# A two-group mixer layer: the attention half of the mixed rows kept feature-major

## The chip, the cores and the metric

One Trainium2 chip, one core. The time is device time in microseconds (us), median of the runs shown. Engines: PE is TensorE (matrix products and turns), DVE is VectorE, ACT is ScalarE, POOL is GpSimd, SP is SyncE, which here only issues transfers.

## The reference, cut to what matters

Two layers, each over 1024 prompt rows and 64 sample rows, all float32. In a layer:

```
h = rms_norm(x) * (1 + scale) + shift
q_a, k_a, v_a, gate_a, ..., gate_b = split(h @ w_in)
# 8 query heads of 64 in 2 groups of 4; each query sees its 256 best keys
p   = softmax(masked logits);  o_a = p @ v_a           # 512 features
o_b = retention(q_b, k_b, v_b)                         # 512 features
mixed = concat(o_a * silu(gate_a), groupnorm(o_b) * silu(gate_b))
x = x + gate * rms_norm(mixed @ w_out)
```

## The kernel before

**Tiles and steps.** Rows are cut into 9 tiles of 128 (eight of the prompt, tile 8 for the sample). A layer is a sequence of steps, one for each pair of a column chunk and a tile, the tile running fastest: one index chunk, four retention chunks, the gate chunk, two attention chunks (one for each key/value group of four heads) and two output chunks, `OUT0` and `OUT1`. Two layers make 180 steps. Every engine walks the same list of steps `i`, each in four quarters `q`; the order of its instructions is written out by hand, and semaphores join the engines. In step `i` PE projects step `i + 1` (two of the eight slices of 128 features in each quarter; three products for a slice, since weights and rows are split into a high and a low part) and in between does the attention work of the steps just behind.

**Stationary and moving operands.** For a projection the rows must lie feature-major (features on partitions, tokens along the free side): `h_hi` holds the high parts, `h_lo` the low parts, a slice of 128 features each in `h_hi[:, k, tile]`. Before the output chunks the mixed rows are written over the tiles of `h_hi` and `h_lo`.

**Attention output.** The slots `EXP_SLOT` to `BACK_SLOT` say how many quarters after an attention step's first quarter its parts run. ACT takes the exponentials (line 1419) and leaves a sum for each row and head in `row_sum`. PE turns the probabilities, ACT copies them to `probsT`, and `weigh_values` (slot 7) multiplies: its result in `out_bank` is feature-major, 128 partitions (two heads of 64 features) by two heads of 128 tokens. ACT copies it to `out_T` (`copy_out`, slot 8, line 1394). PE turns `out_T` back to token-major in two turns of 128x128 (`turn_back`, slot 9). DVE (`finish_attention`, slot 9) takes the reciprocals of the row sums (line 1943), multiplies the turned output by them (line 1949), and then by the gate (line 1956). SP stores the result (line 922) to the DRAM tensor `mixed_dram`, attention half first, retention half behind it.

**Mixed rows.** For a tile `t`, SP loads both halves (`mixed[0]` and `mixed[1]`, line 945) four steps ahead of its `OUT0` step. Three steps ahead, in the last quarter, PE turns the two halves, four turns of 128x128 each, into two of the banks `turn0` and `turn1` (the halves are the units `("mix", l, t, u)`); ACT copies the high parts to `h_hi` (line 1498); at the end of the step DVE subtracts for the low parts (`lower_mixed`, line 1984). PE waits at the start of quarters 0 and 2 of the tile's `OUT0` projection for the banks to be taken. The steps in which this is done are those of the second attention chunk's tiles 6 to 8 and of `OUT0`'s tiles 0 to 5; attention work runs on in them up to `OUT0`'s tile 2.

**The ring of turn banks.** All turns into `turn0` and `turn1` use them by turns, in the order of `plan_units`: a turn waits until the one two places before it has been taken out by ACT or DVE.

**SP's queue.** SP works in order: in a step it issues weight loads (line 806 for `w_out`), stores of keys and values, the attention store of the step three behind (line 922), the load of a gate tile to `gate_in` (line 935), and last the mixed loads; a wait there holds all that is behind it.

Of the kernel before, what the change touches and what calls it, by code (L numbers as in the profile page):

```python
# [28 lines left out]
ALU = mybir.AluOpType  # L29
# [210 lines left out]
EXP_SLOT, TURN_SLOT, VALUE_SLOT, COPY_SLOT, BACK_SLOT = 1, 3, 7, 8, 9  # L240
# [79 lines left out]
def plan_units():  # L320
# [4 lines left out]
    for i in range(-1, STEPS + 2):  # L325
        j = i - 1
        for q in range(QUARTERS):
            if q == group_quarter(i) and 0 <= i < STEPS and ada_group(i) is not None:
                turns.append(("ada", ada_group(i)))
            if q == QUARTERS - 1 and mixed_turn(i):  # L330
                turns += [("mix", *mixed_turn(i), u) for u in (0, 1)]
# [127 lines left out]
def build(nc, x_prompt, x_sample, cache_k_a, cache_v_a, cache_kidx_a, state_s_b, c_prompt, c_sample,  # L459
# [4 lines left out]
    with ExitStack() as ctx:  # L464
# [7 lines left out]
        mixed_dram = nc.dram_tensor("mixed_dram", (NT, P, D), F32, kind="Internal").ap()  # L472
# [168 lines left out]
        att_ready = sem("att_ready")  # L641
# [130 lines left out]
        def _(sp):  # L772
# [75 lines left out]
            for i in range(-1, STEPS + 2):  # L848
# [57 lines left out]
                if roots_ret(i - 1) is not None:  # L906
# [3 lines left out]
                    a = 512 + P * (c - RET0)  # L910
                    ret_stores.add(sp.dma_start(mixed_dram[t - 2:t + 1, :, a:a + P].rearrange("t p n -> p t n"),
# [5 lines left out]
                if kind(i - 3) == "att":  # L917
                    l, c, t = lct(i - 3)
                    n = ATT[i - 3]
                    sp.wait_ge(att_ready, n + 1)  # L920
                    a = 256 * (c - ATT0)
                    att_stores[n % 2].add(sp.dma_start(mixed_dram[t, :, a:a + 256], att_out[:, n % 2, :]))
                if kind(i - 1) == "att":
# [6 lines left out]
                    if t + NT * (c - ATT0) >= 2:  # L930
                        sp.wait_ge(att_ready, n - 1)
# [5 lines left out]
                if 0 <= g < STEPS and lct(g)[1] == OUT0:  # L937
# [4 lines left out]
                    for u in (0, 1):  # L942
                        if t:
                            turns.wait_full(sp, ("mix", l, t - 1, u))
                        sp.dma_start(mixed[u], mixed_dram[t, :, u * 512:(u + 1) * 512]).then_inc(mixed_landed[u], 16)
# [32 lines left out]
        def _(pe):  # L978
# [20 lines left out]
            def project(g, quarter):  # L999
# [5 lines left out]
                if quarter % 2 == 0 and c == OUT0:  # L1005
                    turns.wait_taken(pe, ("mix", l, t, quarter // 2))
# [72 lines left out]
            def turn_back(g):  # L1079

                pe.wait_ge(out_taken, out_ordinal(g) + 1)
                turn(("o", g), [out_T[:, b * P:(b + 1) * P] for b in (0, 1)])
# [95 lines left out]
            for i in range(-1, STEPS + 2):  # L1178
                for q in range(QUARTERS):
# [18 lines left out]
                    if q == QUARTERS - 1 and mixed_turn(i):  # L1198
                        l, t = mixed_turn(i)
                        for u in (0, 1):  # L1200
                            pe.wait_ge(mixed_landed[u], 16 * (l * NT + t + 1))
                            turn(("mix", l, t, u), [mixed[u][:, b * P:(b + 1) * P] for b in range(4)])
# [22 lines left out]
        def _(act):  # L1225
# [152 lines left out]
            def take_probs(n):  # L1378
                g, h = head(n)
                for p, (a, m) in enumerate(att_parts(g)):  # L1380
# [5 lines left out]
                    turns.take(nc.scalar.activation(probsT[2 * (u % 2) + h // 2][:, h % 2, 0:m], turns.bank(key)[:, 0:m],  # L1386
                                                    ACT.Copy), key)

            def copy_out(g):

                act.wait_ge(pv_done, PART_AT[g, len(att_parts(g)) - 1] + 1)
                if ATT[g]:
                    turns.wait_full(act, ("o", ATT_STEPS[ATT[g] - 1]))
                nc.scalar.activation(out_T[:], out_bank[:, 0:256], ACT.Copy).then_inc(out_taken, 1)

            def middle(g, q):
# [16 lines left out]
                if n is not None:  # L1413
# [3 lines left out]
                    if ATT[g] >= 3 and h == 0:  # L1417
                        act.wait_ge(att_ready, ATT[g] - 2)
# [789 lines left out]
```

## Time and profile before

| | |
|---|---|
| median of 3 runs | 1425.72 us (1425.26 to 1426.28) |
| the profiled execution | 1425.64 us, span 1423.8 us |
| PE busy | 1376.7 us (97%) |
| weight loads of PE (PEld) | 1044.2 us (73%) |
| DVE busy | 1011.4 us (71%) |
| ACT busy | 783.8 us (55%) |
| POOL busy | 403.7 us (28%) |
| granted TensorE clock, mean | 0.995 of full |

The span is the time from the first to the last instruction of one execution; the execution's own time also holds what lies around it. A busy share is a mean over stages that have different limits. Matrix products overlap in the array, so the durations of PE rows add up to more than the time they take: what a group costs is the time from its start to the start of what follows. Layer 0 ends near 700 us, and layer 1 repeats it about 680 us later.

### The profile page before, as it was taken

To read this page: it belongs to the slowest core of one execution; us is meant where nothing else is said; L and a number is where in the kernel's file an instruction comes from. 1 tells how busy PE (TensorE), PEld (TensorE's weight loads), DVE (VectorE), ACT (ScalarE), POOL (GpSimd) and SP (SyncE) were. 2 spreads that over 40 slices of the span, in tenths; PEclk is the share of its full clock that TensorE was granted. 3 is DMA by queue.
4 is the path that set the end of the run, shared out by engine and by line. 5 is a ranking of instruction groups with operands and counts; after the bars stand their busy time and mean duration, and the time that the engine had idled before them with its cause. 6 is when DMAs were issued, how large, how long until landed. Compare 5 with 4: busy or idle time off the path is not lost.

```text
span 1423.8 us, 25667 instructions
## 1 busy us (share of the span) xinstructions
PE 1376.7 (97%) x8215; PEld 1044.2 (73%) x8215; DVE 1011.4 (71%) x2991; ACT 783.8 (55%) x1916; POOL 403.7 (28%) x382
## 2 busy tenths in 40 slices
PE   6999999999999999999999999999999999999997
PEld 2765777788887677668877577877888766766886
DVE  0787899999996646542398789999999755564225
ACT  2555666666326666664454566666632566666432
POOL 3741333444431011001287124443343100100100
PEclk9999999999999999999999999999999999999999
DMA  9743343302232112223252111211222211221325
GB/s 309 236 132 111 91 126 111 84 23 60 58 92 66 43 40 70 79 69 106 91 184 66 41 32 47 57 39 44 62 58 82 73 31 50 72 66 61 118 75 178
DMA packets 125196, 122.14 MB, mean 86 GB/s; under 512 B 33256, under 2 KB 94024, under 8 KB 125064
## 3 DMA queue, kind: packets, MB, share of 16 engines
q1 hardware_dynamic: 124608, 120.36, 28.1%
q8 instruction: 69, 1.13, 0.3%
q14 instruction: 63, 0.52, 0.1%
q10 hardware_dynamic: 456, 0.13, 0.0%
HBM read 93.55 MB, written 26.90 MB: 85 GB/s over the span
## 4 chain that ended last, share of the span: by engine, by line
PE 55%; DVE 33%; issue 5%; DMA 3%; POOL 2%; ACT 1%; DVEq 0%; ACTq 0%; SPq 0%; POOLq 0%
DVE U L1785 11%; PE proj L1017 10%; PE proj L1018 10%; PE turn L996 9%; PE proj L1020 9%; PE logit L1046 7%; PE out_bank L1074 5%; PE spare L1046 2%; DVE turned L1740 2%; DVE by_cos_sin L1725 2%; DVE by_cos_sin L1723 2%; DVE probsT_more L1858 2%; DVE probsT_more L1862 1%; POOL h_lo L1563 1%; PE spare L982 1%
## 5 line engine op out<-in xcount | busy, mean ns | idle before, releaser
L1017 PE MATMUL proj<-w_hi,h_hi 128*128 128x512 f32 (+2 forms) x1440 | 575.4, 400 | 3.0 <-POOL h_lo L1563 2.2
L1018 PE MATMUL proj<-w_lo,h_hi 128*128 128x512 f32 (+2 forms) x1440 | 536.0, 372 | 0.0
L1020 PE MATMUL proj<-w_hi,h_lo 128*128 128x512 f32 (+2 forms) x1280 | 478.0, 373 | 0.0
L1557 POOL TENSOR_TENSOR w_lo<-w_raw,w_hi 128x512 fp32r<-128x512 f32 (+2 forms) x160 | 201.5, 1260 | 738.4 <-ACT w_hi L1263 738.1
L1017 PEld LDWEIGHTS proj<-w_hi,h_hi 128*128 128x128 f32 x1440 | 272.7, 189 | 54.9 <-issue 17.9
L1018 PEld LDWEIGHTS proj<-w_lo,h_hi 128*128 128x128 f32 x1440 | 272.9, 189 | 31.1
L1020 PEld LDWEIGHTS proj<-w_hi,h_lo 128*128 128x128 f32 x1280 | 240.9, 188 | 37.1
L1785 DVE TENSOR_SCALAR_CACHE_REDUCE U<-score,cand 128x384 bf16<-128x384 f32 x310 | 222.9, 751 | 2.4 <-DVE cand L1802 0.3
L1046 PE MATMUL logit<-keys,queries 64*64 64x512 f32 (+4 forms) x908 | 130.8, 516 | 2.4 <-ACT U L1406 1.6
L1386 ACT ACTIVATE probsT_more<-turn 128x512 f32<-128x512 f32 (+3 forms) x156 | 76.1, 490 | 93.2 <-PE turn L996 92.9
L996 PEld LDWEIGHTS turn<-ident,U 128*128 128x128 f32 x604 | 68.5, 140 | 55.7 <-issue 39.7
L996 PE MATMUL turn<-ident,U 128*128 128x128 f32 x604 | 97.7, 282 | 4.5 <-ACT probsT_more L1386 2.6
L1263 ACT ACTIVATE w_hi<-w_raw 128x512 fp32r<-128x512 f32 (+2 forms) x160 | 95.0, 595 | 11.6 <-DMA w_raw<-in_w_in_dram 11.6
L1419 ACT ACTIVATE U<-U,neg_max 128x384 f32<-128x384 f32 (+7 forms) x108 | 81.6, 755 | 22.9 <-DVE neg_max L1936 22.4
L1573 POOL TENSOR_TENSOR rstd<-means,minus_half 128x3 f32<-128x3 f32 (+2 forms) x42 | 32.1, 765 | 215.1 <-DVE means L1913 148.2
L1438 ACT ACTIVATE U<-score,cand 128x896 bf16<-128x896 f32 x62 | 64.6, 1043 | 33.5 <-DVE cand L1823 33.5
L1740 DVE TENSOR_TENSOR turned<-by_cos_sin 128x256 f32<-128x256 f32 (+1 forms) x126 | 73.8, 586 | 9.6
L1723 DVE TENSOR_TENSOR by_cos_sin<-rows,cos_b 128x256 f32<-128x256 f32 (+1 forms) x108 | 52.1, 483 | 35.9 <-ACT rows L1319 33.1
L1074 PE MATMUL out_bank<-probsT_more,U 128*64 128x256 f32 x468 | 75.2, 385 | 0.0
L1931 DVE CUSTOM_DVE_ANT_0 U<-logit,score 128x512 f32<-128x512 f32 (+3 forms) x71 | 41.1, 584 | 46.8 <-PE logit L1046 46.7
L1438 ACT ACTIVATE probsT_more<-score,cand 128x1024 bf16<-128x1024 f32 x62 | 70.4, 1136 | 0.0
L1584 POOL TENSOR_SCALAR U<-U,probs_last,rstd 128x128 f32<-128x128 f32 x72 | 64.3, 902 | 0.0
(203 smaller groups left out, 2064.3 us busy)
## 6 DMA issues: line engine op xcount, KB each, us to landing
w_raw<-in_w_in_dram SPq DMA_DIRECT2D x80, 256.0 KB, 3.3
probsT_more<-in_w_ada_dram SPq DMA_DIRECT2D x64, 256.0 KB, 3.8
score<-mixed_dram SPq DMA_DIRECT2D x36, 256.0 KB, 3.1
score<-in_w_ada_dram SPq DMA_DIRECT2D x32, 256.0 KB, 5.0
w_raw<-in_w_out_dram SPq DMA_DIRECT2D x32, 256.0 KB, 3.5
U<-in_x_prompt_dram SPq DMA_DIRECT2D x12, 512.0 KB, 4.2
mixed_dram<-U SPq DMA_DIRECT2D x24, 192.0 KB, 2.1
gates_dram<-U SPq DMA_DIRECT2D x18, 256.0 KB, 2.0
```

The source lines that it names most:

```text
L996: ins = nc.tensor.transpose(ring.bank(key)[:, n * P:(n + 1) * P], piece, ident[:])
L1017: nc.tensor.matmul(out, h_hi[:, k, tile], hi, start=(k == 0), stop=False)
L1018: ins = nc.tensor.matmul(out, h_hi[:, k, tile], lo, start=False, stop=(t == SAMPLE and k == KT - 1))
L1020: ins = nc.tensor.matmul(out, h_lo[:, k, tile], hi, start=False, stop=(k == KT - 1))
L1046: ins = nc.tensor.matmul(ring.bank(key)[out_, 0:m], queries[rows_, HILO[g] % 2, h // 2, out_], keys[rows_, k0 + a:k0 + a + m], start=True, ...
L1074: ins = nc.tensor.matmul(out_bank[HD * pair:HD * pair + HD, 0:256], v, probsT[part + pair][:, :, b * P:(b + 1) * P], start=(kb == 0), stop ...
L1263: nc.scalar.activation(w_hi[:, s % WS, 0:w], w_raw[:, n % RAWS, 0:w], ACT.Copy).then_inc(w_hi_ready, 1)
L1419: nc.scalar.activation(probs[n % 4][:, 0:w], probs[n % 4][:, 0:w], ACT.Exp, bias=neg_max[:, n % 4:n % 4 + 1], scale=ATT_SCALE, accum_out=r ...
L1438: nc.scalar.activation(tested[n % 2][:, 0:valid_keys(t)], scores(t)[:, 0:valid_keys(t)], ACT.Sign, bias=cand[:, col:col + 1].bitcast(F32) ...
L1557: nc.gpsimd.tensor_tensor(w_lo[:, s % WS, 0:w], w_raw[:, n % RAWS, 0:w], w_hi[:, s % WS, 0:w].bitcast(F32), ALU.subtract).then_inc(w_lo_re ...
L1740: signal(nc.vector.tensor_tensor(turned[:, ro % 2, 0:w], by_cos[:, 0:w], by_sin[:, 0:w], ALU.add), rope_done, ro + 1)
L1785: ins = nc.vector.tensor_scalar(found[:, n % 2, 0:valid_keys(t)], s, cand[:, j:j + 1].bitcast(F32) if b else 0.0, extra(t), ALU.is_ge, ALU ...
```

## The change

The order of the product is turned round. The gate, token-major as loaded, is multiplied in its place by the reciprocal row sums (`scale_gate`, a new part at slot 6), and PE turns this scaled gate instead of the attention output. `finish_attention` multiplies the turned gate by `out_T`, so the output stays feature-major. The heads are laid into `probsT` in another order, so that the partitions of `out_bank` match those of the turned gate. The output is stored to `att_dram` as it lies and loaded as it lies: `mixed[0]` holds four slices of features, ready for `h_hi`. The units `("mix", l, t, 0)` are gone from the ring; ACT copies the high part of that half straight from `mixed[0]`, DVE subtracts straight from it, and a semaphore `mix_low_ready` tells PE and SP. The retention half goes as before, through `ret_dram`.

```diff
@@ -237,7 +237,7 @@
-EXP_SLOT, TURN_SLOT, VALUE_SLOT, COPY_SLOT, BACK_SLOT = 1, 3, 7, 8, 9
+EXP_SLOT, TURN_SLOT, GATE_SLOT, VALUE_SLOT, COPY_SLOT, BACK_SLOT = 1, 3, 6, 7, 8, 9
@@ -328,7 +328,7 @@
             if q == QUARTERS - 1 and mixed_turn(i):
-                turns += [("mix", *mixed_turn(i), u) for u in (0, 1)]
+                turns.append(("mix", *mixed_turn(i), 1))
             logits += [("l", j, h, p) for h, p in dots_at(i, q)]
...
@@ -917,9 +919,9 @@
                     n = ATT[i - 3]
-                    sp.wait_ge(att_ready, n + 1)
+                    turns.wait_taken(sp, ("o", i - 3))
                     a = 256 * (c - ATT0)
-                    att_stores[n % 2].add(sp.dma_start(mixed_dram[t, :, a:a + 256], att_out[:, n % 2, :]))
+                    att_stores[n % 2].add(sp.dma_start(att_dram[t, :, a:a + 256], att_out[:, n % 2, :]))
                 if kind(i - 1) == "att":
@@ -928,7 +930,7 @@
                     if t + NT * (c - ATT0) >= 2:
-                        sp.wait_ge(att_ready, n - 1)
+                        turns.wait_full(sp, ("o", ATT_STEPS[n - 2]))
                     else:
@@ -939,10 +941,12 @@
                         st.wait(sp)
-                    for u in (0, 1):
-                        if t:
-                            turns.wait_full(sp, ("mix", l, t - 1, u))
-                        sp.dma_start(mixed[u], mixed_dram[t, :, u * 512:(u + 1) * 512]).then_inc(mixed_landed[u], 16)
+                    if t:
+                        sp.wait_ge(mix_low_ready, l * NT + t)
+                    sp.dma_start(mixed[0], att_dram[t]).then_inc(mixed_landed[0], 16)
+                    if t:
+                        turns.wait_full(sp, ("mix", l, t - 1, 1))
+                    sp.dma_start(mixed[1], ret_dram[t]).then_inc(mixed_landed[1], 16)
                 if kind(i) == "out" and lct(i)[1] == OUT1:
@@ -1002,8 +1006,10 @@
                     pe.wait_ge(h_lo_ready, hidden_half(l, t, quarter // 2) + 1)
-                if quarter % 2 == 0 and c == OUT0:
-                    turns.wait_taken(pe, ("mix", l, t, quarter // 2))
+                if quarter == 0 and c == OUT0:
+                    pe.wait_ge(mix_low_ready, l * NT + t + 1)
+                if quarter == 2 and c == OUT0:
+                    turns.wait_taken(pe, ("mix", l, t, 1))
                 if quarter == 0:
@@ -1078,8 +1084,9 @@
-                pe.wait_ge(out_taken, out_ordinal(g) + 1)
-                turn(("o", g), [out_T[:, b * P:(b + 1) * P] for b in (0, 1)])
+                n = ATT[g]
+                pe.wait_ge(gate_scaled, n + 1)
+                turn(("o", g), [gate_in[:, n % 2, b * P:(b + 1) * P] for b in (0, 1)])
@@ -1197,9 +1204,8 @@
                         l, t = mixed_turn(i)
-                        for u in (0, 1):
-                            pe.wait_ge(mixed_landed[u], 16 * (l * NT + t + 1))
-                            turn(("mix", l, t, u), [mixed[u][:, b * P:(b + 1) * P] for b in range(4)])
+                        pe.wait_ge(mixed_landed[1], 16 * (l * NT + t + 1))
+                        turn(("mix", l, t, 1), [mixed[1][:, b * P:(b + 1) * P] for b in range(4)])
                     middle(i - 1, q)
@@ -1383,14 +1389,14 @@
                         act.wait_ge(pv_done, u - 1)
-                    turns.take(nc.scalar.activation(probsT[2 * (u % 2) + h // 2][:, h % 2, 0:m], turns.bank(key)[:, 0:m],
+                    turns.take(nc.scalar.activation(probsT[2 * (u % 2) + h % 2][:, h // 2, 0:m], turns.bank(key)[:, 0:m],
                                                     ACT.Copy), key)
             def copy_out(g):
                 act.wait_ge(pv_done, PART_AT[g, len(att_parts(g)) - 1] + 1)
                 if ATT[g]:
-                    turns.wait_full(act, ("o", ATT_STEPS[ATT[g] - 1]))
+                    turns.wait_taken(act, ("o", ATT_STEPS[ATT[g] - 1]))
                 nc.scalar.activation(out_T[:], out_bank[:, 0:256], ACT.Copy).then_inc(out_taken, 1)
...
@@ -1492,11 +1498,12 @@
                         act.wait_ge(proj_done, step_of(l, OUT0 - 1, t) + 1)
-                        for u in (0, 1):
-                            key = ("mix", l, t, u)
-                            turns.wait_full(act, key)
-                            nc.scalar.activation(high_half(t, u), by_slice(turns.bank(key)[:], t),
-                                                 ACT.Copy).then_inc(mix_hi_ready, 1)
+                        act.wait_ge(mixed_landed[0], 16 * (l * NT + t + 1))
+                        nc.scalar.activation(high_half(t, 0), by_slice(mixed[0], t), ACT.Copy).then_inc(mix_hi_ready, 1)
+                        key = ("mix", l, t, 1)
+                        turns.wait_full(act, key)
+                        nc.scalar.activation(high_half(t, 1), by_slice(turns.bank(key)[:], t),
+                                             ACT.Copy).then_inc(mix_hi_ready, 1)
                     middle(i - 1, q)
...
@@ -1936,24 +1943,26 @@
-            def finish_attention(g):
+            def scale_gate(g):
                 n = ATT[g]
                 dve.wait_ge(probs_ready, (n + 1) * GROUP)
                 do(nc.vector.reciprocal(inv_sum[:], row_sum[:, n % 3, :]))
+                dve.wait_ge(gate_landed[n % 2], 16 * (n // 2 + 1))
                 fence()
+                gate = gate_in[:, n % 2, :].rearrange("p (h e) -> p h e", e=HD)
+                signal(nc.vector.tensor_tensor(gate, gate, inv_sum[:].unsqueeze(2).to_broadcast([P, GROUP, HD]), ALU.mult),
+                       gate_scaled, n + 1)
+
+            def finish_attention(g):
+
+                n = ATT[g]
+                dve.wait_ge(out_taken, out_ordinal(g) + 1)
                 turns.wait_full(dve, ("o", g))
                 if n >= 2:
                     dve.wait_ge(att_stored[n % 2], 16 * (n // 2))
-                dst = att_out[:, n % 2, :]
-                take(turns, nc.vector.tensor_tensor(
-                    dst.rearrange("p (r c e) -> p c r e", r=2, e=HD),
-                    turns.bank(("o", g))[:, 0:256].rearrange("p (c r e) -> p c r e", r=2, e=HD),
-                    inv_sum[:].rearrange("p (r c) -> p c r", r=2).unsqueeze(3).to_broadcast([P, 2, 2, HD]), ALU.mult),
-                     ("o", g))
-                dve.wait_ge(gate_landed[n % 2], 16 * (n // 2 + 1))
-                fence()
-                signal(nc.vector.tensor_tensor(dst, dst, gate_in[:, n % 2, :], ALU.mult), att_ready, n + 1)
+                take(turns, nc.vector.tensor_tensor(att_out[:, n % 2, :], turns.bank(("o", g))[:, 0:256], out_T,
+                                                    ALU.mult), ("o", g))
@@ -1978,11 +1987,13 @@
-                for u in (0, 1):
-                    key = ("mix", l, t, u)
-                    dve.wait_ge(mix_hi_ready, hidden_half(l, t, u) + 1)
-                    take(turns, nc.vector.tensor_tensor(low_half(t, u), by_slice(turns.bank(key)[:], t),
-                                                        high_half(t, u).bitcast(F32), ALU.subtract), key)
+                dve.wait_ge(mix_hi_ready, hidden_half(l, t, 0) + 1)
+                signal(nc.vector.tensor_tensor(low_half(t, 0), by_slice(mixed[0], t), high_half(t, 0).bitcast(F32),
+                                               ALU.subtract), mix_low_ready, l * NT + t + 1)
+                key = ("mix", l, t, 1)
+                dve.wait_ge(mix_hi_ready, hidden_half(l, t, 1) + 1)
+                take(turns, nc.vector.tensor_tensor(low_half(t, 1), by_slice(turns.bank(key)[:], t),
+                                                    high_half(t, 1).bitcast(F32), ALU.subtract), key)
@@ -2120,6 +2131,8 @@
                         row_maxima(j, q)
+                    if att_step(i, q, GATE_SLOT) is not None:
+                        scale_gate(att_step(i, q, GATE_SLOT))
                     if att_step(i, q, BACK_SLOT) is not None:
```

## Rows read from the trace of the kernel before

**Rows 1.** The page's chain that ended last: share of the span by engine.

```profile
PE 55%; DVE 33%; issue 5%; DMA 3%; POOL 2%; ACT 1%; DVEq 0%; ACTq 0%; SPq 0%; POOLq 0%
```

**Rows 2.** One stretch: start:end, length, then busy us per engine, clock, DMA.

```profile
586.00:656.00 70.00, 68.98 (x478) 47.50 (x477) 30.77 (x94) 43.28 (x98) 5.20 (x4) 1.00 0.24 76
```

**Rows 3.** Timeline of PE, attention over: start, length, engine, line, op, tile, count.

```profile
655.58 1.03 PE L996 MATMUL turn<-ident,score 128*128 128x128 f32 x8
656.37 0.48 PE L1017 MATMUL proj<-w_hi,h_hi 128*128 128x512 f32 x1
```

**Rows 4.** Timeline of PE: mixed turns beside attention, and what follows each.

```profile
586.42 1.23 PE L996 MATMUL turn<-ident,score 128*128 128x128 f32 x8
587.58 0.43 PE L1046 MATMUL logit<-keys,queries 64*64 64x256 f32 x2
...
601.14 1.06 PE L996 MATMUL turn<-ident,score 128*128 128x128 f32 x8 [0.35 <-ACT keys L1367]
602.13 0.88 PE L1046 MATMUL logit<-keys,queries 64*64 64x384 f32 x8
...
618.41 1.31 PE L996 MATMUL turn<-ident,score 128*128 128x128 f32 x8
619.65 0.65 PE L1046 MATMUL spare<-keys,queries 64*64 64x512 f32 x2
...
647.33 1.04 PE L996 MATMUL turn<-ident,score 128*128 128x128 f32 x8
648.30 1.52 PE L1074 MATMUL out_bank<-probsT_more,U 128*64 128x256 f32 x12
```

**Rows 5.** Timeline of PE, groups of four turns, and what follows.

```profile
445.39 0.60 PE L996 MATMUL turn<-ident,U 128*128 128x128 f32 x4
445.75 0.42 PE L1017 MATMUL proj<-w_hi,h_hi 128*128 128x384 f32 x1
...
632.40 0.60 PE L996 MATMUL turn<-ident,probs_last 128*128 128x128 f32 x4
632.92 0.88 PE L1046 MATMUL logit<-keys,queries 64*64 64x384 f32 x8
```

**Rows 6.** Timeline of PE, last tile of the layer.

```profile
674.61 1.04 PE L996 MATMUL turn<-ident,score 128*128 128x128 f32 x8
676.29 1.06 PE L996 MATMUL turn<-ident,post_gate 128*128 128x128 f32 x8 [0.65 <-DVE h_hi L1984]
```

**Rows 7.** Line 996, instructions by tile: count, ns min/median/max, first and last start.

```profile
L996 PE MATMUL turn<-ident,score x144: 270/272/302, 586.4 to 1355.5; 128*128 128x128 f32 x144
```

**Rows 8.** Chain of waits, 692 to 700 us: start, length, what.

```profile
692.58 0.24 PE proj L1020
...
698.78 4.54 DMA U<-in_x_prompt_dram
```

**Rows 9.** Page, DMA issues: count, KB each, us to landing.

```profile
w_raw<-in_w_out_dram SPq DMA_DIRECT2D x32, 256.0 KB, 3.5
```

**Rows 10.** Timeline of SP and ACT: an output weight load and its use.

```profile
657.81 0.43 SPq L806 DMA_DIRECT2D w_raw<-in_w_out_dram  x1
...
664.63 0.65 ACT L1263 ACTIVATE w_hi<-w_raw 128x512 fp32r<-128x512 f32 x1
```

**Rows 11.** Lines 1943 and 1956, instructions by tile.

```profile
L1943 DVE RECIPROCAL inv_sum<-row_sum x36: 165/168/171, 446.0 to 1330.0; 128x4 f32<-128x4 f32 x36
...
L1956 DVE TENSOR_TENSOR score<-score x36: 424/425/427, 446.7 to 1333.7; 128x256 f32<-128x256 f32 x36
```

**Rows 12.** Timeline of DVE, the fourth quarter of a step; idle before in brackets.

```profile
483.47 0.48 DVE L1931 CUSTOM_DVE_ANT_0 U<-logit,score,row_max 128x256 f32<-128x256 f32 x1 [0.92 <-PE logit L1046]
```

**Rows 13.** Timeline of POOL and DVE: a 64-column sum beside GpSimd, and alone.

```profile
436.08 1.13 POOL L1557 TENSOR_TENSOR w_lo<-w_raw,w_hi 128x384 fp32r<-128x384 f32 x1 [4.99 <-ACT w_hi L1263]
...
436.48 0.81 DVE L1738 TENSOR_TENSOR turned<-by_cos_sin 128x64 f32<-128x64 f32 x1
...
451.77 0.23 DVE L1738 TENSOR_TENSOR turned<-by_cos_sin 128x64 f32<-128x64 f32 x1
```

More of the change, by code:

```diff
@@ L469, in sem @@
             return ctx.enter_context(nc.semaphore(name))
-        mixed_dram = nc.dram_tensor("mixed_dram", (NT, P, D), F32, kind="Internal").ap()
+        ret_dram = nc.dram_tensor("ret_dram", (NT, P, 512), F32, kind="Internal").ap()
+        att_dram = nc.dram_tensor("att_dram", (NT, P, 512), F32, kind="Internal").ap()
         gates_dram = nc.dram_tensor("gates_dram", (NT, P, 512), F32, kind="Internal").ap()
@@ L640, in build @@
         ret_out = sem("ret_out")
-        att_ready = sem("att_ready")
+        gate_scaled = sem("gate_scaled")
+        mix_low_ready = sem("mix_low_ready")
         y_squared = sem("y_squared")
@@ L909, in _ @@
                     o = RET[j] % 6 - 2
-                    a = 512 + P * (c - RET0)
-                    ret_stores.add(sp.dma_start(mixed_dram[t - 2:t + 1, :, a:a + P].rearrange("t p n -> p t n"),
+                    a = P * (c - RET0)
+                    ret_stores.add(sp.dma_start(ret_dram[t - 2:t + 1, :, a:a + P].rearrange("t p n -> p t n"),
                                                 o_raw[:, o:o + 3, :]))
@@ L1417, in middle @@
                     if ATT[g] >= 3 and h == 0:
-                        act.wait_ge(att_ready, ATT[g] - 2)
+                        act.wait_ge(gate_scaled, ATT[g] - 2)
                     nc.scalar.activation(probs[n % 4][:, 0:w], probs[n % 4][:, 0:w], ACT.Exp,
@@ L1534, in _ @@
                     if s == 0:
-                        act.wait_ge(att_ready, (l + 1) * NKV * NT)
+                        turns.wait_taken(act, ("o", ATT_STEPS[(l + 1) * NKV * NT - 1]))
                         act.wait_ge(att_stored[0], 16 * NT * (l + 1))
```

## The prediction

> **What bounds the kernel now.** I read the chain of waits first: the reader is to see that PE carries 55% of the span and DVE 33% [rows 1]. DVE's part lies in the search stages, which the change does not touch. Then the stretch in which the mixed rows are turned beside attention: PE is busy 68.98 of 70 us, DVE 30.77 and ACT 43.28 [rows 2]. So in the stretch where turns go away PE is the bound, and its order of work sets the time. In the timeline of PE after attention has ended, eight mixed turns start at 655.58 and the next projection at 656.37 with nothing idle between [rows 3]: the turns are paid in full.
>
> **What is removed: half of the mixed turns.** Nine tiles in each of two layers lose four turns of 128x128, 72 of the 144 [rows 7]. I price them by start to start, since their rows overlap.
>
> - Tiles 5, 6 and 7, turned between projections: eight turns cost 656.37 - 655.58 = 0.79 us [rows 3]; four such turns cost 445.75 - 445.39 = 0.36 us [rows 5]. Saved 0.43 each, 1.29 us.
> - Tiles 0, 1 and 2, turned ahead of logits: eight cost 1.16, 0.99 and 1.24 us [rows 4]; four cost 632.92 - 632.40 = 0.52 us [rows 5]. Saved 0.64, 0.47 and 0.72, together 1.83 us. That this is more than half has a reason: the second group of four now waits for the bank that the queries' turn has just filled, and the single group of the new kernel needs only the older bank. On tile 1 the first group itself waits 0.35 us for ACT to take the keys [rows 4]; the new single group stands in that very place of the ring, so that wait stays.
> - Tiles 3 and 4, ahead of the value products: eight cost 648.30 - 647.33 = 0.97 us [rows 4] on tile 4, and I take it for tile 3 too. Four cost 0.52, taken from the group ahead of logits [rows 5], which has a like change of stationary operand behind it. Saved 0.45 each, 0.90 us.
> - Tile 8, with the turns of the post gate behind it: these start 1.68 us after the mixed turns, 0.65 of it spent waiting for DVE to take a mixed bank [rows 6]. In the new kernel the first post-gate group finds a free bank and runs in that gap; the second waits for DVE to take the retention half, which by the same chain (four turns, one copy, one subtraction) comes at about 676.29. One group of four moves into the gap: saved 0.40 us (0.79 / 2).
>
> Sum for a layer: 1.29 + 1.83 + 0.90 + 0.40 = 4.42 us; for two, **8.8 us**. Ends for this term: at least 18 x 0.36 = 6.5 us, four turns at the price of the isolated group; at most half of the eight plus the whole waits, 18 x 0.72 = 13.0 us, the largest single case everywhere. I take 8.8, case by case.
>
> **What only changes its operand.** PE's two turns of `turn_back` take `gate_in` in place of `out_T`: two turns for two, cost 0. ACT's copy of the attention half reads SBUF in place of PSUM, and so does DVE's subtraction; both engines have over a third of the stretch free [rows 2], and their results are needed a full step later, at the tile's own `OUT0` projection. Cost taken 0, with 18 x 0.3 = 5 us as the far end, if a third of a microsecond of each came out on PE. `out_T` is now read by DVE, so `copy_out` waits for the bank taken instead of filled, but that is three quarters of a step before. The transfers carry the same bytes.
>
> **What is moved: the reciprocal and one product on DVE.** They go from slot 9 to slot 6. Their sizes are 0.168 and 0.425 us [rows 11], with the hand-overs 0.7 us. At slot 6 they run in the third quarter, behind its row maxima; queued behind them are the row maxima of the fourth, and behind these ACT's exponentials and PE's turns. In that place DVE idles for PE: the shortest such wait that I found for a long tile is 0.92 us [rows 12]. So 0.7 us is hidden, though not by much. At slot 9, where the same 0.7 us disappears, DVE mostly waits for PE as well, so nothing is gained. Net 0; bounds: -0.2 us on each of 36 steps (-7 us, if a logit bank comes free sooner) and the whole 0.7 exposed (+25 us, a rival below). The new wait for the gate tile at slot 6: it is issued in the second quarter of the step before, five quarters earlier; a transfer of like size lands in 3.5 us [rows 9], and the shortest step here is 655.58 - 647.33 = 8.3 us [rows 3, 4]. Hidden.
>
> **What is added on SP.** The load of `mixed[0]` for the next tile now waits until DVE has subtracted, not only until PE has turned. Behind it stand the load of `mixed[1]` and a load of `w_out`. Beside attention DVE does this last in its step, a few us after PE's turns, but from tile 0's turns to tile 1's it is 601.14 - 586.42 = 14.7 us [rows 4]. In the output steps the copy and subtraction of the attention half no longer wait for PE, so they come early in the step, and `mixed[1]` goes out when it goes now. The `w_out` load issued at 657.81 lands at 661.3 [rows 9, 10] and is used at 664.63 [rows 10]: 3.3 us of cover. Cost 0; if the cover is gone, each output step pays the excess.
>
> At this point the Trainium skill speaks against the change. The row: a 64-column sum on DVE takes 0.23 us alone, and 0.81 us when a GpSimd subtraction runs across it [rows 13]. The page "SBUF — State Buffer", section "SBUF: two separate sides", says that a VectorE instruction with two SBUF inputs and a GpSimd instruction that reads SBUF take an exclusive lock on shared ports, and the later one waits for the whole of the other. By that rule, and the trace agrees, the attention half's subtraction, which had one PSUM input, can now be held up by GpSimd's weight subtraction. By the one GpSimd row shown this is at most 1.13 us for a tile, inside the cover of 3.3 us; without the cover it would be 18 x 1.13 = 20 us.
>
> **Does the saving reach the end?** The stage after the output chunks is a chain that starts from PE's last product: 692.58 PE, then ACT, DVE, POOL and SP, and at 698.78 the load of the next rows [rows 8]. It has no clock of its own, so it starts 4.4 us sooner and passes this on to layer 1, whose DVE-bound search starts with it. I take it whole.
>
> **Sum.** The profiled execution took 1425.64 us with a span of 1423.8 us. 1425.64 - 8.8 = 1416.8; the median, 1425.72, stands 0.08 above it, so **1416.9 us**.
>
> **Rivals.**
>
> *The turns cost their full duration.* A turn's row lasts 0.272 us [rows 7]; 72 x 0.272 = 19.6 us, so 1406.1 us. Against it: eight took 0.79 us, 0.099 each [rows 3]. The Trainium skill, "TensorE: Matmul & The Clock Gate", section "Part 4: PE-mode transpose", gives about 275 ns for one in a kernel, and the trace agrees on the row's duration; by that figure for each turn it would be an estimate of 19.8 us. The start to start decides against it. Chance 2%.
>
> *More than the turns.* The shorter DVE work at slot 9 and the freer ring let attention steps close up by 0.1 us each, 36 x 0.1 = 3.6 us: 1413.3 us. For it: DVE's queue is shorter by 0.7 us where it is followed by row maxima. Against it: those mostly wait for PE's logits. Chance 6%.
>
> *Partly given back.* The wait on SP or the port lock costs about half of the gain, as 8 output steps with 0.5 us each, or one layer's gain is swallowed at its boundary: 1425.7 - 4.4 = 1421.3 us. For it: SP's order. Against it: the cover of 3.3 us. Chance 9%.
>
> *The saving stays local.* The turns go, but PE waits at their place for the same copies and exponentials as before: 1425.7 us, no change. For it: ACT is busy 43 of 70 us there [rows 2]. Against it: PE goes on without idling behind the turns [rows 3, 4]. Chance 5%.
>
> *Slower.* `scale_gate` at slot 6 becomes a wait: DVE delays the fourth quarter's row maxima, ACT's exponentials follow late, and PE waits for them at its next turns. It decides where DVE's idle time in that place is under 0.7 us; exposed in all 36 steps it is 36 x 0.7 = 25 us, 1416.9 + 25 = 1442 us; it has to be half exposed to outweigh the gain. For it: 0.92 us is a small margin, and a faster PE narrows it. Against it: all waits there are at or above it. Chance 5%.
>
> The forecast itself has the remaining 73%. The measurement of this kernel tells about 0.2% (2.9 us) from no change. Faster by more than that: forecast, full duration, more, and partly given back, 90%; within it 5%; slower 5%. The range 1412.5 to 1421.5 us takes in the second and third rival and leaves out about 12%.
>
> **What would show it.** Right: 72 fewer turns at line 996 in all; those out of the `score` tile stay at 144, since the scaled gate lies in it (72 for the mixed rows, 72 for `turn_back`), and those out of `U`, which holds `out_T`, fall by 72; 0.36 us from turns to projection on tiles 5 to 7; eight post-gate turns that no longer stand together behind one wait; the layer's last product 4.4 us earlier, and the same again in layer 1; DVE's reciprocal followed by a product ahead of the fourth quarter's row maxima with idle time still left there. Wrong: PE rows of line 996 that wait for exponentials longer than now; a wait of ACT for `w_raw` in the output steps; a stage other than the two with mixed turns that changes its length by more than 1 us.

## The result, and the profile after

The changed kernel takes 1416.34 us (median of 6 runs, 1415.57 to 1419.52) against 1425.01 us of the kernel before in the same comparison (1424.44 to 1426.28): ratio 0.9941, 95% interval 0.993 to 0.9951, 8.7 us faster. Forecast was 1416.9 us, 8.8 us faster.

From the page of the changed kernel: span, busy time and count of instructions by engine, and the chain that ended last. PE's busy time falls by 9.6 us, its count by 72; the chain's shares stay within a point of [rows 1]. DVE's busy time rises from 1011.4 to 1017.0 us; most of that is explained below under "The port".

```profile
span 1414.9 us, 25505 instructions
PE 1367.1 (97%) x8143; PEld 1033.5 (73%) x8143; DVE 1017.0 (72%) x2991; ACT 783.9 (55%) x1916; POOL 404.7 (29%) x382
...
PE 54%; DVE 34%; issue 5%; POOL 3%; DMA 2%; ACT 2%; DVEq 0%; ACTq 0%; SPq 0%; POOLq 0%
```

The stretch that answers to [rows 2], now 583 to 651 us: PE is still the engine that fills it.

```profile
583.00:651.00 68.00, 67.08 (x468) 45.40 (x466) 32.66 (x101) 45.87 (x103) 5.21 (x4) 1.00 0.25 78
```

The turns by tile (count, ns min/median/max). Turns out of `score` stay at 144, half of them now the gate's; those out of `U`, where `out_T` lies, went from 604 to 532. One turn lasts as long as in [rows 7].

```profile
L1000 PE MATMUL turn<-ident,U x532: 270/273/332, 114.8 to 1317.3; 128*128 128x128 f32 x178
...
L1000 PE MATMUL turn<-ident,score x144: 270/272/302, 445.7 to 1346.7; 128*128 128x128 f32 x144
```

PE's timeline around the mixed turns of tiles 1, 2, 4, 5 and 8, answering to [rows 3, 4 and 6] (start, length, what, count; idle before in brackets):

```profile
600.64 0.63 PE L1000 MATMUL turn<-ident,score 128*128 128x128 f32 x4 [0.34 <-ACT keys L1373]
601.20 0.88 PE L1052 MATMUL logit<-keys,queries 64*64 64x384 f32 x8
...
617.48 0.60 PE L1000 MATMUL turn<-ident,score 128*128 128x128 f32 x4
618.00 0.65 PE L1052 MATMUL spare<-keys,queries 64*64 64x512 f32 x2
...
645.25 0.60 PE L1000 MATMUL turn<-ident,score 128*128 128x128 f32 x4
645.78 1.52 PE L1080 MATMUL out_bank<-probsT_more,U 128*64 128x256 f32 x12
...
653.07 0.60 PE L1000 MATMUL turn<-ident,score 128*128 128x128 f32 x4
653.43 0.47 PE L1023 MATMUL proj<-w_hi,h_hi 128*128 128x512 f32 x1
...
670.83 0.60 PE L1000 MATMUL turn<-ident,score 128*128 128x128 f32 x4
671.26 0.60 PE L1000 MATMUL turn<-ident,post_gate 128*128 128x128 f32 x4
672.36 0.65 PE L1000 MATMUL turn<-ident,post_gate 128*128 128x128 f32 x4 [0.50 <-DVE h_hi L1995]
672.77 0.48 PE L1023 MATMUL proj<-w_hi,h_hi 128*128 128x512 f32 x1
```

Four turns ahead of logits take 0.56 and 0.52 us, ahead of value products 0.53, ahead of a projection 0.36. On tile 8 the first post-gate group runs at once and the second waits 0.50 us for DVE.

The clearest reading of where the time went is a table of the start of each step's first projection product, read from PE's timeline in both traces. The two traces differ by up to 0.15 us in the first steps and at one retention step, and by up to 1 us in the first steps of layer 1; elsewhere the differences move only where the change acts.

| step of layer 0 whose projection starts | before, us | after, us | difference | moved by (layer 1) |
|---|---|---|---|---|
| 2nd attention chunk, tile 7 | 576.72 | 576.83 | +0.11 | |
| tile 8 (behind mixed tile 0) | 591.29 | 590.78 | -0.51 | -0.62 (-0.63) |
| OUT0 tile 0 (mixed 1) | 606.43 | 605.51 | -0.92 | -0.41 (-0.42) |
| OUT0 tile 1 (mixed 2) | 624.69 | 623.04 | -1.65 | -0.73 (-0.71) |
| OUT0 tile 2 (mixed 3) | 640.48 | 638.41 | -2.07 | -0.42 (-0.43) |
| OUT0 tile 3 (mixed 4) | 649.75 | 647.23 | -2.52 | -0.45 (-0.44) |
| OUT0 tiles 4, 5, 6 (mixed 5 to 7) | 669.07 | 665.27 | -3.80 | -0.42, -0.42, -0.44 (-0.42, -0.43, -0.43) |
| OUT0 tile 7 (mixed 8, post gate) | 677.11 | 672.77 | -4.34 | -0.54 (-0.54) |

Layer 0 gives 4.45 us and layer 1 gives 4.45 us. Nothing in the attention steps before, where DVE's work was moved, changes its length by 0.1 us.

### The profile page after: what moved, and what is told of

Same layout as the page of the kernel before. It is cut to its first block, busy times and chain, and to the rows that moved or that the text cites. A ratio compares the mean times of both kernels' runs of the same rounds, so it can differ in the third digit from the quotient of the medians.

```text
span 1414.9 us, 25505 instructions
## 1 busy us (share of the span) xinstructions
PE 1367.1 (97%) x8143; PEld 1033.5 (73%) x8143; DVE 1017.0 (72%) x2991; ACT 783.9 (55%) x1916; POOL 404.7 (29%) x382
## 4 chain that ended last, share of the span: by engine, by line
PE 54%; DVE 34%; issue 5%; POOL 3%; DMA 2%; ACT 2%; DVEq 0%; ACTq 0%; SPq 0%; POOLq 0%
DVE U L1792 12%; PE proj L1023 10%; PE proj L1024 9%; PE proj L1026 9%; PE turn L1000 9%; PE logit L1052 7%; PE out_bank L1080 5%; PE spare L1052 2%; DVE turned L1747 2%; DVE by_cos_sin L1732 2%; DVE by_cos_sin L1730 2%; DVE probsT_more L1865 2%; DVE probsT_more L1869 1%; POOL h_lo L1570 1%; DVE U L1886 1%
## 5 line engine op out<-in xcount | busy, mean ns | idle before, releaser
L1000 PEld LDWEIGHTS turn<-ident,U 128*128 128x128 f32 x532 | 60.5, 140 | 52.5 <-issue 37.1
L1000 PE MATMUL turn<-ident,U 128*128 128x128 f32 x532 | 88.2, 282 | 2.7 <-DVE U L1981 1.7
```

The costliest lines, as they stand in the source:

```text
L1000: ins = nc.tensor.transpose(ring.bank(key)[:, n * P:(n + 1) * P], piece, ident[:])
```

## The experiments

Each ran beside the kernel before on the same chip. "Steps" means the table above, made for that kernel.

### 1. Four spare turns in the same bank

```diff
                 ring.wait_free(pe, key)
+                for n in range(spare_turns):          # 4 for ("mix", l, t, 1)
+                    nc.tensor.transpose(ring.bank(key)[:, n * P:(n + 1) * P], pieces[n], ident[:])
```

> The changed kernel, with four spare turns of 128x128 ahead of the four of each tile's retention half, into the same bank (their result is overwritten). PE has its old number of turns, but the ring of banks, ACT, DVE and SP are as in the changed kernel. Theory (PE's time in the turns is the gain): 3 x 0.43 + the turns ahead of logits and value products at 0.43 to 0.45 each = about 0.43 x 18 = 7.7 us of the 8.8 come back, so about 1424.0 us; the missing 1 us are the waits for the second bank on tiles 0 and 2 and at the post gate. Rival (the gain is in the bank waits and in what ACT and DVE need not wait for): under 3 us come back, about 1418 us.

Measured: 1425.23 us against 1425.73 us of the kernel before, ratio 0.9998 (0.9989 to 1.0007). Steps: each mixed tile costs 0.41 to 0.49 us more than in the changed kernel, 3.9 us a layer. Against the kernel before, 0.13, 0.28 and 0.12 us remain on mixed tiles 0, 2 and 8, 0.53 us a layer. PE's timeline of this kernel, mixed tile 6 (spare group, real group, projection):

```profile
661.08 0.60 PE L1000 MATMUL turn<-ident,score 128*128 128x128 f32 x4
661.51 0.60 PE L1002 MATMUL turn<-ident,score 128*128 128x128 f32 x4
661.87 0.47 PE L1025 MATMUL proj<-w_hi,h_hi 128*128 128x512 f32 x1
```

The two groups start 0.43 us apart and the projection 0.79 us behind the first, as in [rows 3]. So of the gain 7.8 us are PE's time in 72 turns, and 1.06 us are left for the second bank that PE had to wait for: in the trace of the kernel before the fifth turn starts 0.27 us behind the fourth on tile 0 and 0.36 us on tile 2, where it is 0.11 us without a wait, and on tile 8 there are the 0.65 us of [rows 6]. Counted by the medians 0.5 us are left instead of 1.06, inside the interval.

### 2. The attention half turned again, all else as changed

```diff
-                turns.append(("mix", *mixed_turn(i), 1))
+                turns += [("mix", *mixed_turn(i), u) for u in (0, 1)]
...
+                        for u in (0, 1):
+                            turn(("mix", l, t, u), [mixed[u][:, b * P:(b + 1) * P] for b in range(4)])
```

ACT, DVE and SP follow the turned banks again as before.

> The changed kernel, but the attention half is turned by PE again into its own bank, and ACT and DVE read it there, as before; the scaled gate, the product and the stores stay as changed (the attention half's values end up turned the wrong way, so the output is not the reference's). Theory (all of the gain is this half's turns and their place in the ring, the rest of the change is worth nothing): the kernel before's time, 1425.0 us within 0.5, and the same start of each output step as in the kernel before. Rival (the rearranged gate work earns or costs something): more than 1 us away from it.

Measured: 1425.32 against 1425.73 us, ratio 0.9996 (0.9987 to 1.0005). Steps: no attention or output step of either layer changes its length against the kernel before by 0.1 us. Turning the gate in place of the output, its new order of heads and its stores are worth nothing in time by themselves.

### 3. The kernel before, with only DVE's work moved

The edit, shortened:

```diff
+            def scale_gate(g):        # slot 6: reciprocal, gate *= reciprocal
...
             def finish_attention(g):  # slot 9: one product
-                    inv_sum[:].rearrange(...), ALU.mult), ("o", g))
-                signal(nc.vector.tensor_tensor(dst, dst, gate_in[:, n % 2, :], ALU.mult), att_ready, n + 1)
+                    gate_in[:, n % 2, :].rearrange(...), ALU.mult)
```

> The kernel before, with only the work on DVE moved: reciprocal and product of gate and reciprocals at slot 6, one product (turned output times scaled gate) at slot 9; PE still turns the output, both halves are loaded and turned as before. Theory (the DVE move is free both ways): 1425.0 us within 0.5, each projection step starting where it starts in the kernel before. Rival 1 (the 0.7 us at slot 6 reaches PE): up to +25 us if on all 36 steps, +3 us if only on the long tiles. Rival 2 (slot 9 was on the path): -3 us or more.

Measured: 1425.35 against 1425.73 us, ratio 0.9998 (0.9988 to 1.0008), and again no moved step in attention or output. The move is free both ways.

### 4. Two, four and six more products at slot 6

```diff
+                for _ in range(2):                    # 4 and 6 in the next two
+                    do(nc.vector.tensor_tensor(gate, gate, inv_sum..., ALU.mult))
+                    fence()
```

> The changed kernel, with the product of gate and reciprocals done three times in a row at slot 6 instead of once (the output is not the reference's): 2 x 0.53 = 1.06 us more on DVE in that place, where the trace of the changed kernel shows idle time of 0.30 to 0.44 us left on tiles 4 to 6. Theory A (DVE's idle time is all the cover there is): on long tiles 0.6 to 0.8 us of each is exposed, together 36 steps at 0.3 to 0.6, 10 to 20 us more, about 1430 us. Theory B (the row maxima have more slack of their own, since ACT's exponentials and PE's turns come quarters later): under 2 us more, at most 1418.5 us.

> The changed kernel, with the product of gate and reciprocals done five times at slot 6 (output not the reference's): 4 x 0.46 = 1.8 us more on DVE. Two more (0.9 us) cost nothing and six more (2.8 us) cost 30 us, most of it on the tiles of 6 to 8 key blocks. Theory (a threshold: up to some delay ACT's exponentials still come before PE's turns two quarters later, and past it each step pays all of the excess): six more exposed about 1.7 us on each of 7 to 9 steps a layer, so the threshold lies near 1.1 us more and four more cost 0.7 to 0.9 us on each of these, 10 to 16 us, about 1430 us. Rival (the cost grows from the first added instruction on, in proportion): 20 us, 1436 us.

> The changed kernel, with the product of gate and reciprocals done seven times at slot 6 (output not the reference's): about 6 x 0.46 = 2.8 us more on DVE there than in the changed kernel, 3.5 us with what is there. With two more nothing was lost, so the cover is more than DVE's own idle time. Theory (the row maxima are first needed by PE's turns two quarters later, with the value products between, so the cover is one quarter, 2 to 3 us, beyond the idle time): partly exposed, 0.3 to 1 us on about half of the 36 steps, 1422 to 1434 us. Rival (DVE's time there is never on PE's path): 1416.5 us as before.

Measured: two more 1416.7 us (ratio 0.9937, 0.9922 to 0.9952), nothing lost that the medians show; four more 1426.57 us (1.0006, 0.9997 to 1.0015), 9 to 10 us lost; six more 1446.19 us (1.0144, 1.013 to 1.0158), about 30 us lost. First DVE in the changed kernel in the place of [rows 12], where 0.30 us of idle time is left:

```profile
482.58 0.17 DVE L1950 RECIPROCAL inv_sum<-row_sum 128x4 f32<-128x4 f32 x1
482.86 0.42 DVE L1954 TENSOR_TENSOR score<-score,inv_sum 128x256 f32<-128x256 f32 x1
483.58 0.48 DVE L1938 CUSTOM_DVE_ANT_0 U<-logit,score,row_max 128x256 f32<-128x256 f32 x1 [0.30 <-PE logit L1052]
```

Then the same place with two more, and behind it ACT's exponential:

```profile
482.59 0.88 DVE L1955 TENSOR_TENSOR score<-score,inv_sum 128x256 f32<-128x256 f32 x2
483.51 0.42 DVE L1957 TENSOR_TENSOR score<-score,inv_sum 128x256 f32<-128x256 f32 x1
483.97 0.48 DVE L1938 CUSTOM_DVE_ANT_0 U<-logit,score,row_max 128x256 f32<-128x256 f32 x1
...
484.69 0.94 ACT L1425 ACTIVATE U<-U,neg_max 128x768 f32<-128x768 f32 x1 [1.81 <-DVE neg_max L1943]
```

DVE has no idle time left, and the exponential waits for it 1.81 us against 1.16 us in the changed kernel; yet the steps there are no longer than before. The one step that moves in each layer is that of mixed tile 0, by 0.22 us. My reading is that the exponential's result is wanted only by PE's turns two quarters later, with the value products between. With four more, three steps in a row pay 0.69 to 0.86 us in each layer, those whose projection starts are the first attention chunk's tile 8 and the second's tiles 0 and 1 (the attention work of the longest tiles stands there), and 1.84 us are lost ahead of the one where mixed tile 0 begins; together 4.3 us a layer. With six more, twelve steps of layer 0 pay 0.16 us or more, up to 3.68 us. PE's waits in the kernel with six more (total us, times, longest):

```profile
PE turn L1000 <- ACT U L1392: 10.2, 8, 1.6
...
PE turn L1000 <- DVE h_lo L1998: 7.0, 6, 2.0
...
PE turn L1000 <- ACT probsT_more L1392: 4.6, 8, 1.5
PE logit L1052 <- DVE row_max L1938: 4.1, 7, 1.1
```

In the changed kernel these four waits are 1.0, none, 1.6 and 0.3. The late results come in as waits for ACT's copies, for the bank of the mixed turn (`lower_mixed` stands behind it on DVE), and for logit banks. So almost all of the cost sets in between 0.9 and 1.8 us of added work. Theory A, that DVE's idle time is all the cover, is out with two more, where theory B's bound, 1418.5 us, held, and the rival of a cost in proportion, 1436 us, with four more. My prices were off all the same. For four more I had 10 to 16 us on 7 to 9 steps of a layer; it was four steps of a layer and 8.6 us in both layers. For six more I had at most 1434 us, and it took 1446 us: steps paid up to 3.68 us, where I had 1 us at most. Why the step of mixed tile 0 pays more than the 2.8 us of added work no run shows.

### 5. The gate scaled later

```diff
-EXP_SLOT, TURN_SLOT, GATE_SLOT, VALUE_SLOT, COPY_SLOT, BACK_SLOT = 1, 3, 6, 7, 8, 9
+EXP_SLOT, TURN_SLOT, GATE_SLOT, VALUE_SLOT, COPY_SLOT, BACK_SLOT = 1, 3, 8, 7, 8, 9
```

> The changed kernel with GATE_SLOT 8 for 6: reciprocal and product run one quarter ahead of PE's turn of the gate. Theory (DVE keeps up with PE, and the turn is issued 1.5 to 2 us after the quarter's row maxima): within 0.5 us of the changed kernel, 1416.5 us. Rival (the early slot is what makes the new order free): PE waits for DVE at the gate's turn, 36 x 0.3 us or more, 1427 us or more.

Measured: 1426.96 us, ratio 1.0011 (1.0001 to 1.002): the whole gain is lost again. Steps: 0.8 to 1.4 us on each of five steps of a layer, 5.2 us together, those whose projection starts are tiles 5 and 6 of the first attention chunk and 4 to 6 of the second. DVE and PE of this kernel at the first of them:

```profile
454.63 0.69 DVE L1938 CUSTOM_DVE_ANT_0 U<-logit,score 128x512 f32<-128x512 f32 x1 [0.92 <-PE logit L1052]
...
456.22 0.15 DVE L1943 TENSOR_SCALAR neg_max<-row_max 128x1 f32<-128x1 f32 x1
456.29 0.17 DVE L1950 RECIPROCAL inv_sum<-row_sum 128x4 f32<-128x4 f32 x1
456.56 0.42 DVE L1954 TENSOR_TENSOR score<-score,inv_sum 128x256 f32<-128x256 f32 x1
...
455.86 0.49 PE L1000 MATMUL turn<-ident,U 128*128 128x128 f32 x3
457.04 0.44 PE L1000 MATMUL turn<-ident,score 128*128 128x128 f32 x2 [0.69 <-DVE score L1954]
```

DVE comes to the reciprocal only when it has done the row maxima of that quarter, at 456.29, while PE has the turns of the probabilities behind it and waits 0.69 us for the scaled gate. DVE is not short of time: just before, it idled 0.92 us for PE's logits. It is the order of its queue that makes the gate late, since the row maxima that need those logits stand ahead of it. The theory behind this run, no loss, failed: I had taken the distance from the long tiles. The rival's total came true, but on ten steps with 0.8 to 1.4 us, not on 36 with 0.3.

> The changed kernel with GATE_SLOT 7 for 6. At slot 8 PE waited for DVE's product at the gate's turn on the steps of tiles 3 to 6, 0.8 to 1.4 us each, 10.4 us in all. Theory (one quarter of lead is enough to be done when PE comes to the turn, since a quarter lasts 1.5 us or more): 1416.4 us as with slot 6. Rival (the row maxima of the fourth quarter push it out as well): half of slot 8's loss, about 1421 us.

Measured with slot 7: 1420.16 us, ratio 0.996 (0.9946 to 0.9974), 3.4 us lost in the trace, and not on the steps that slot 8 hit: 0.62, 0.60 and 0.47 us on those of mixed tiles 0, 1 and 2. There the work stands on DVE right ahead of `lower_mixed`, and PE waits for the mixed bank, which it does not do in the changed kernel (PE's waits with slot 7: total us, times, longest):

```profile
PE turn L1000 <- DVE h_lo L1995: 2.7, 6, 0.6
```

My theory, no loss, failed here too. The total came near the rival's 1421 us, by another way than it said. Slot 6 is the one of the three with cover on both sides.

### 6. The other order of the two mixed loads

```diff
-                    if t:
-                        sp.wait_ge(mix_low_ready, l * NT + t)
-                    sp.dma_start(mixed[0], att_dram[t]).then_inc(mixed_landed[0], 16)
                     if t:
                         turns.wait_full(sp, ("mix", l, t - 1, 1))
                     sp.dma_start(mixed[1], ret_dram[t]).then_inc(mixed_landed[1], 16)
+                    if t:
+                        sp.wait_ge(mix_low_ready, l * NT + t)
+                    sp.dma_start(mixed[0], att_dram[t]).then_inc(mixed_landed[0], 16)
```

> The changed kernel with the two mixed loads in the other order: SP waits for PE's turn of the retention half first, then for DVE's subtraction of the attention half, so that the wait for DVE no longer stands ahead of the retention half's load. Theory (the wait that was added on SP costs nothing): 1416.5 us within 0.5, no step moved. Rival (the added wait delays the retention half or the weight load): 1 to 4 us faster.

Measured: 1416.02 us, ratio 0.9933 (0.9919 to 0.9946), which is the changed kernel's within the interval; no step in attention or output is moved. So the wait for DVE ahead of the retention half's load costs nothing. The load of `w_out` stands behind both waits in either order; for it the trace of the changed kernel decides, below.

### 7. The post gate's turns one step later

```diff
-    if (c, t) == (OUT0, 5):
+    if (c, t) == (OUT0, 6):
         return l, 0
-    if (c, t) == (OUT0, 6):
+    if (c, t) == (OUT0, 7):
         return l, 1
...
+                        if t == 7:     # ACT, ahead of the copy to y0 that overwrites mixed[0]
+                            act.wait_ge(mix_low_ready, (l + 1) * NT)
```

> The changed kernel with the two turns of the post gate one step later each (OUT0's tiles 6 and 7 in place of 5 and 6), and a wait of ACT for the last low part ahead of the output that overwrites the attention half. The turns then stand in steps without mixed turns. Theory (what is left of the wait for the bank at tile 8 is 0.50 us a layer, and it goes): two layers times 0.5 us, about 1 us under the changed kernel, 1415.4 us, shown by the step starts in the trace rather than by the median. Rival (the post gate's rows then come too late for the first residual of OUT1): 1 us or more slower.

Measured: 1415.29 us (1414.83 to 1415.67), ratio 0.9927 (0.9915 to 0.994). PE's timeline of this kernel:

```profile
669.96 0.60 PE L1000 MATMUL turn<-ident,score 128*128 128x128 f32 x4
670.31 0.48 PE L1023 MATMUL proj<-w_hi,h_hi 128*128 128x512 f32 x1
...
675.89 1.03 PE L1000 MATMUL turn<-ident,post_gate 128*128 128x128 f32 x8
676.68 0.47 PE L1023 MATMUL proj<-w_hi,h_hi 128*128 128x512 f32 x1
```

The projection follows the four turns after 0.35 us, and the post gate's eight cost their 0.79 us a step later. Steps: 1.58 us gained at the first place, 0.79 us given back at the second and 0.11 us at the step behind it, 0.66 us a layer, somewhat more than the wait of 0.50 us. The lowest median of the study is this kernel's, but its distance to the changed kernel is inside the intervals; only the steps show it.

## Why the prediction was right, point by point

- **The turns.** Terms of a layer, forecast and measured: mixed tile 0, 0.64 and 0.62; tile 1, 0.47 and 0.41; tile 2, 0.72 and 0.73; tiles 3 and 4, 0.45 each and 0.42, 0.45; tiles 5 to 7, 0.43 each and 0.42, 0.42, 0.44; tile 8, 0.40 and 0.54. Sum 4.42 and 4.45 us. The sum agrees better than its terms: tile 1 was 0.06 too high and tile 8 0.14 too low, and that they nearly cancel is luck, as is the agreement of the medians, 8.8 and 8.7 us, whose interval is 7 to 10 us. By the spans it is 8.9 us. Pricing a group by the start of what follows, at each of its places, is what made it come out; the durations of the rows would have said 19.6 us.
- **Tile 1** gave less, mostly since its four turns cost 0.56 us behind the wait for the keys, not the 0.52 of a group that runs freely. **Tile 8** gave more: I had the second post-gate group start as late as the first one before, 1.68 us behind the mixed turns, and it starts 672.36 - 670.83 = 1.53 us behind them. The chain is the same, four turns, one copy, one subtraction, and in neither kernel does the other half stand ahead of it on ACT or DVE. ACT's copy starts 0.63 us behind the first turn (before: 0.70), DVE's subtraction 0.42 behind that (0.41), PE 0.48 behind that (0.57). Why the two hand-overs got shorter by 0.07 and 0.09 us no run shows.
- **What only changes its operand**, and the new gate turns: cost 0, shown by experiment 2, for the gate turns and `copy_out`, as a difference to the kernel before under 0.1 us in each step. In that kernel ACT and DVE read the attention half from PSUM again; that reading it from SBUF costs nothing is seen in experiment 1, where they do and PE has its old number of turns: no attention or output step there is longer than in the kernel before by 0.1 us.
- **DVE's move**: cost 0, shown by experiment 3. The reason was incomplete, though. The rival "slower" was said to decide where DVE's idle time falls under 0.7 us. Experiment 4 took that idle time away with two more products and only 0.22 us a layer were lost: there is more cover behind it, by my reading the two quarters from an exponential to PE's turns. And what I treated as free to be placed anywhere is not: at slot 8 the same work costs the whole gain, at slot 7 over a third of it.
- **SP.** In the output steps the load of the attention half goes out early, at 657.89, and the retention half's waits for PE as ever; the `w_out` load issued at 659.98 is used at 667.09, 7.1 us later, landing takes about half of that. It is issued 0.64 us behind the start of its step's projection (659.34), in the kernel before 1.44 us behind it ([rows 3 and 10]), and in neither trace does ACT wait for a `w_out` load. The retention half's load is settled by experiment 6. SP's queue and ACT's use of the weights in the changed kernel:

```profile
657.89 0.32 SPq L946 DMA_DIRECT2D score<-att_dram  x1
659.61 0.32 SPq L949 DMA_DIRECT2D score<-ret_dram  x1
659.98 0.43 SPq L808 DMA_DIRECT2D w_raw<-in_w_out_dram  x1
...
667.09 0.64 ACT L1269 ACTIVATE w_hi<-w_raw 128x512 fp32r<-128x512 f32 x1
```

- **The port.** GpSimd's weight subtraction and DVE's subtraction of the attention half now do meet, on tiles 6, 7 and 8 of each layer. The changed kernel's POOL and DVE on tile 6, and the same subtraction on tile 4, with nothing across it:

```profile
655.97 1.29 POOL L1564 TENSOR_TENSOR w_lo<-w_raw,w_hi 128x512 fp32r<-128x512 f32 x1 [6.53 <-ACT w_hi L1269]
...
656.45 1.36 DVE L1991 TENSOR_TENSOR h_lo<-score,h_hi 128x512 fp32r<-128x512 f32 x1 [1.41 <-ACT h_hi L1502]
...
645.10 0.69 DVE L1991 TENSOR_TENSOR h_lo<-score,h_hi 128x512 fp32r<-128x512 f32 x1 [1.67 <-ACT h_hi L1502]
```

In the kernel of experiment 6, where the attention half is loaded later, tile 6's subtraction starts after POOL's has ended:

```profile
657.36 0.69 DVE L1991 TENSOR_TENSOR h_lo<-score,h_hi 128x512 fp32r<-128x512 f32 x1 [2.67 <-ACT h_hi L1502]
```

So the subtraction from two SBUF operands takes 1.36 us where GpSimd runs across it, and 0.69 us where it does not. It ends 0.55 us after POOL does, as one that had to let the other finish first. In experiment 1 one of them started 0.92 us behind POOL's subtraction instead of 0.48, and it too ended 0.55 us after it, having taken 0.92 us. This is the exclusive lock of the Trainium skill, "SBUF — State Buffer", section "SBUF: two separate sides", and the trace agrees. It stayed within the cover, as forecast: DVE idles over 2 us behind it. Experiment 6 confirms this: there no such subtraction meets GpSimd's, DVE's busy time is back at 1011.8 us, and the time is the same.
- **The saving reached the end.** Layer 0's 4.45 us are still there, within 0.1 us, when layer 1's attention begins (4.48 us), and the whole span is 8.9 us shorter.

## What to carry to other kernels

Price turns and products by start to start in the exact neighbourhood from which they are removed, with and without the group, and count the bank each of them waits for. When a product can be formed with either factor turned, turn the one that is ready early; but work moved ahead on another engine has cover only in certain places of the step, so try the neighbouring places: here the same two instructions cost 0, 3.4 or 10.4 us. A table of the start of each step shows tenths of a microsecond where medians of whole runs do not.

## What the hardware showed that was not expected

The cost of work on DVE is not in proportion to it: 0.9 us more on each attention step cost 0.4 us in all by the steps, 1.8 us 9 to 10 us and 2.8 us about 30 us. The DVE subtraction whose two operands lie in SBUF doubled, 0.69 to 1.36 us, on the tiles where GpSimd's subtraction ran across it. Whether the one with an operand in PSUM would have been held up too is open: in no run does it meet GpSimd's. And the doubled one cost nothing in time.
